# Dilated attention: turning queries and keys inside the next projection's last groups

## The chip, the cores and the metric

The kernel runs on one core of a Trainium2 chip. The metric is the device time of one execution in microseconds (us); lower is better. Three executions of the kernel before gave 2934.13, 2935.09 and 2937.26 us, so the median is 2935.09 us.

TensorE (PE) multiplies, VectorE (DVE) and ScalarE (ACT) do elementwise work, GpSimd (POOL) here splits weights, and SyncE (SP) issues the loads. Each engine has an instruction queue of its own, and the queues meet only at semaphores.

## The reference

Two transformer blocks in float32, on 512 tokens of 1024 features. The change lies in the dilated attention mixer of the second block alone: a projection to queries, keys and values for three patterns, a rotation of the first 16 features of each query and key head, a banded softmax attention per pattern, and a merge of the three by their log-denominators.

```
proj = (h @ w_in).reshape(B, S, 3, 3, 16, 64)          # pattern, q/k/v, head, feature
for g, (window, dil) in enumerate(((128, 1), (512, 4), (2048, 16))):
    q, k = partial_rotary(proj[:, :, g, 0]), partial_rotary(proj[:, :, g, 1])
    o, lse = dilated_band_attention(q, k, proj[:, :, g, 2], dil, window // dil)
o = softmax(lse over g) weighted sum of the three o;  return o @ w_out
```

## The kernel before

The engines' queues are written out by hand; no scheduler moves anything. The dilated stage is six cycles, v = 0 to 5: three patterns (g = v % 3) for each half of the 16 heads.

**Projection.** Queries, keys and values of a cycle are 512 x 512 each. `project(v, i)` computes one of 12 groups: i = 0 to 3 are the four token tiles of the queries, 4 to 7 of the keys, 8 to 11 of the values. A float32 product is made of three matmuls on split operands (`pass3`, L696 to L698: high by high, low by high, high by low), so a group is 2 halves of the contraction x 4 x 3 = 24 matmuls, and each half has a weight block of its own.

**Weights.** ACT makes a block's high part (`split_high`, L1365, 512 KB of weights), POOL the low part (`split_low`, L2458). There are two slots. The first half's slot is free when the first half of a kind's fourth group (i = 3, 7, 11) is done: PE raises `block_used`, ACT waits for it in `half_read` (in `empty_group`), and splits. The second half's slot is free when that group is done (`next_block`). PE waits for POOL in `block_ready`. I call the step from i = 3 to 4, 7 to 8 and 11 to the next cycle's 0 a weight change.

**Attention.** A cycle has 16 units of 2 heads (g = 0, v = 0 and 3) or 8 units of 4 heads. For unit u, PE computes `scores(u)`; DVE masks them and takes the maximum (L2313, L2319, L2320); ACT takes the exponential (L1669); PE turns the probabilities (`turn_probs`, L1153); ACT copies them out of PSUM (`copy`, L1663); PE multiplies by the values (`times_values`, L1166). PE's `unit(u)` is turn_probs(u), scores(u + 2), times_values(u - 1). ACT's `unit(u)` is the exponential of u and then the copy of u - 1.

**How they are mixed.** While cycle v attends, PE projects cycle v + 1. The table `units_after(v)` says how many units stand behind each of the 12 groups, and both PE and ACT read it. With 16 units a cycle has one to three behind each group; with 8 units it has 1, 0, 0, 2, 0, 0, 1, 2, 0, 0, 0, 2. On ACT only the first unit of a group stands ahead of `empty_group`, the second behind it.

**Between cycles.** DVE rotates queries and keys (`rotate`, L1803 to L1809) three units before the end. When all units are done, PE turns queries and keys by 8 x 4 transposes (L730) into two alternating PSUM banks, DVE copies each of the 8 chunks out (L2285), and then `scores(0)` of the next cycle starts (L1144). Cycle 0's turns stand behind its own 12 groups; cycle 5 has no projection beside it.

Of the kernel before, what the change touches and what calls it, by code (L numbers as in the profile page):

```python
# [28 lines left out]
P = 128  # L29
T = 512  # L30
NT = T // P
# [3 lines left out]
HH = 8  # L35
# [52 lines left out]
def two_blocks_kernel(nc, a):  # L88
    ctx = ExitStack()

    def at(name, kb, shape, dt=F32):
        return nc.alloc_sbuf_tensor_at(name, shape, dt, offset=int((kb + 16) * 1024))
# [124 lines left out]
    rot = at("rot", AR + 40, [P, 4, 8, 8, 8])  # L217
# [218 lines left out]

    def units_after(v):
        return [1, 1, 1, 2, 1, 1, 1, 2, 1, 1, 1, 3] if v % 3 == 0 else [1, 0, 0, 2, 0, 0, 1, 2, 0, 0, 0, 2]  # L440


    GATE_UNITS = [3] * 8
# [242 lines left out]
    def _(pe):  # L686
# [396 lines left out]
        phase_end(7)  # L1083
        phase_mark()

        def project(v, i):

            kind, t = divmod(i, NT)
            n, m = B_DIL + (v * 3 + kind) * 2, 12 * v + i
            if m >= 2:  # L1090
                pe.wait_ge(dl_evac, m - 1)
            for kh in range(2):
                if t == 0:
                    block_ready(n + kh)
                wh, wl = weights((n + kh) % 2, 4)
                for k in range(4):
                    sta = [tokens(x, 4 * kh + k, t, min(v % 3, 1)) for x in hh]
                    last = pass3(G[2 + m % 2][:, :], sta, (wh[:, k, :], wl[:, k, :]),
                                 kh + k == 0, kh == 1 and k == 3)
                if kh == 0 and t == NT - 1:  # L1100
                    last.then_inc(block_used, 1)
            last.then_inc(dl_out, 1)

        def first_two(c):

# [7 lines left out]
                    last.then_inc(dl_out, 1)  # L1113

        turn_norm(3, first_two)
        for i in range(2, 12):
            project(0, i)
        unit0 = 32
        for v in range(6):
            g = v % 3  # L1120
            pe.wait_ge(dl_rot, v + 1)
            if v:
                pe.wait_ge(at_copied, unit0)
            for kind in range(2):
                for m in range(4):
                    turn([qk[:, 4 * kind + t, m * P:(m + 1) * P] for t in range(NT)])
            pe.wait_ge(turn_free, chunk[0])
            pe.wait_ge(dl_evac, 12 * (v + 1))
            hu = 2 if g == 0 else 4
            per_tile = HH // hu  # L1130
            units = NT * per_tile
# [39 lines left out]
            def unit(u):  # L1171
                turn_probs(u)
                if u + 2 < units:
                    scores(u + 2)
                if u >= 1:
                    times_values(u - 1)

            scores(0)
            scores(1)
            u = 0  # L1180
            if v < 5:
                for i in range(12):
                    project(v + 1, i)
                    for _ in range(units_after(v)[i]):
                        unit(u)
                        u += 1
            while u < units:
                unit(u)
                u += 1
            times_values(units - 1)  # L1190
            unit0 += units
        phase_end(9)

# [160 lines left out]
    def _(act):  # L1354
# [298 lines left out]
        for v in range(6):  # L1653
            g = v % 3
            chunk[0] += 8
            hu = 2 if g == 0 else 4
            w = T // hu
            per_tile = HH // hu
            units = NT * per_tile

            def copy(u):
                act.wait_ge(at_turned, unit0 + u + 1)
                act.activation(dPT[:, u % 3, :], TB[u % 2][:, :], ACT.Copy).then_inc(at_copied, 1)  # L1663

            def unit(u):
                act.wait_ge(at_max, unit0 + u + 1)
                for e in range(hu):
                    col = HH * (u // per_tile) + first_head(u % per_tile, hu) + 2 * e
                    last = act.activation(dsc[:, u % 3, e * w:(e + 1) * w], dsc[:, u % 3, e * w:(e + 1) * w],  # L1669
                                          ACT.Exp, bias=nmx[:, col:col + 1], accum_out=rsum[:, col:col + 1])  # L1670
                last.then_inc(at_prob, 1)
                if u:
                    copy(u - 1)

            u = 0
            if v < 5:
# [109 lines left out]
    def _(dve):  # L1786
# [471 lines left out]
        phase_mark()  # L2258

        stored = [dl_stored0, dl_stored1]  # L2260
        def rotate(v):

            order = min(v % 3, 1)
            dve.wait_ge(dl_evac, 12 * v + 8)
            qv = qk[:, :, :].rearrange("p a (h d) -> p a h d", h=HH)
            x1, x2 = qv[:, :, :, 0:8], qv[:, :, :, 8:16]
            cos = cst[:, C_COS + 64 * order:C_COS + 64 * order + 64].rearrange("p (a f) -> p a f", f=8)\
                .unsqueeze(2).broadcast_to([P, 8, 8, 8])
            sin = cst[:, C_SIN + 64 * order:C_SIN + 64 * order + 64].rearrange("p (a f) -> p a f", f=8)\
                .unsqueeze(2).broadcast_to([P, 8, 8, 8])  # L2270
# [7 lines left out]
        rotate(0)  # L2278
        unit0 = 32
        for v in range(6):  # L2280
            g = v % 3
            for m in range(8):
                src = turned_chunk()
                dst = dqT[:, m, :] if m < 4 else dkT[:, m - 4, :]
                dve.tensor_copy(dst, src[:, :]).then_inc(turn_free, 1)  # L2285
            hu = 2 if g == 0 else 4
            w = T // hu
            per_tile = HH // hu
# [13 lines left out]
            for u in range(units):  # L2302
# [23 lines left out]
            tile_end(NT - 1)  # L2326

            dve.wait_ge(dl_ln, v + 1)
            add(lse[:, :, :], lse[:, :, :], mx[:, :].rearrange("p (t h) -> p t h", h=HH)).then_inc(dl_lse, 1)
# [273 lines left out]
```

## Time and profile before

| what | us |
|---|---|
| median of three executions | 2935.09 |
| the profiled execution itself | 2938.49 |
| its span in the trace | 2936.5 |
| PE busy (88% of the span) | 2591.9 |
| DVE, ACT, POOL busy | 1257.6, 970.6, 851.1 |

The times in the rows below are counted from the start of the span. The dilated stage's six cycles lie between about 1018 and 1625 us. A matmul's row shows its modelled duration, which overlaps the next one's; the distance from start to start is what a matmul costs. The granted clock is TensorE's, as a share of full speed; it has two levels, half (1.2 GHz) and full (2.4 GHz), and a value between them is a mean over a stretch.

### The profile page before, as it was taken

The numbers are of one execution on the slowest core, as the hardware profiler recorded it, in microseconds if no ns is written. First come the engines' busy times: TensorE is split into PE (matmuls) and PEld (weight loads), VectorE is DVE, ScalarE is ACT, GpSimd is POOL, SyncE is SP. The second block draws the span as 40 slices with busy tenths as digits, with TensorE's granted clock in tenths as the row PEclk, the third lists the DMA queues.
The fourth block names the chain that finished last, engine by engine and source line by source line (L and its number), as shares of the span: only waits on it lengthen the run. The fifth ranks groups of instructions, "written<-read, shape, count | busy, mean of one in ns | idle before, by whom it ended". The sixth has DMA issues, their size and how long they took to land.

```text
span 2936.5 us, 30199 instructions
## 1 busy us (share of the span) xinstructions
PE 2591.9 (88%) x11362; PEld 2033.7 (69%) x11362; DVE 1257.6 (43%) x1826; ACT 970.6 (33%) x1582; POOL 851.1 (29%) x328
## 2 busy tenths in 40 slices
PE   5997987599993899999998489999788999899997
PEld 4675666455552698878888378888575656688886
DVE  2285443688884223333324534233303335342423
ACT  3233322366662233433333132222322223332222
POOL 2321112134441321322222234344322111144443
PEclk9988878599996999999997699999888878799999
DMA  4411114399982211221111223322211100023321
GB/s 133 154 57 44 43 58 160 136 361 390 387 341 101 72 57 44 72 72 65 56 53 51 95 72 100 100 95 85 87 58 43 44 29 29 29 86 101 100 87 71
DMA packets 208824, 309.71 MB, mean 105 GB/s; under 512 B 23120, under 2 KB 138416, under 8 KB 199504
## 3 DMA queue, kind: packets, MB, share of 16 engines
q1 hardware_dynamic: 194800, 295.53, 29.1%
q0 software_dynamic: 7392, 12.70, 1.2%
q8 instruction: 73, 1.20, 0.2%
q10 hardware_dynamic: 6528, 0.03, 0.1%
q14 instruction: 31, 0.25, 0.0%
HBM read 296.58 MB, written 22.64 MB: 109 GB/s over the span
## 4 chain that ended last, share of the span: by engine, by line
issue 56%; PE 22%; POOL 11%; DVE 6%; DMA 2%; ACT 2%; POOLq 0%; SPq 0%; DVEq 0%; ACTq 0%; PEldq 0%
POOL w_low L2458 10%; PE bank L1057 4%; PE bank L696 3%; PE bank L697 3%; PE bank L698 3%; PE bank L1041 2%; PE bank L1036 2%; DMA w_ring<-in_w_gate 2%; DVE idx L1931 1%; DVE max L1930 1%; PE bank L901 1%; PE bank L883 1%; PE bank L832 1%; PE bank L730 1%; PE bank L1166 1%
## 5 line engine op out<-in xcount | busy, mean ns | idle before, releaser
L2458 POOL TENSOR_TENSOR w_low<-raw,w_high 128x2048 fp32r<-128x2048 f32 x149 | 683.6, 4590 | 1736.5 <-ACT w_high L1365 1736.5
L696 PE MATMUL bank<-h_high,w_high 128*128 128x512 f32 x1120 | 453.3, 405 | 18.0 <-DVE h_low L1823 8.2
L697 PE MATMUL bank<-h_low,w_high 128*128 128x512 f32 x1120 | 446.0, 398 | 0.0
L698 PE MATMUL bank<-h_high,w_low 128*128 128x512 f32 x1120 | 444.8, 397 | 0.0
L1365 ACT ACTIVATE w_high<-raw 128x2048 fp32r<-128x2048 f32 x149 | 284.5, 1910 | 342.9 <-PE bank L698 319.7
L696 PE MATMUL bank<-w_high,h_high 128*128 128x512 f32 (+1 forms) x832 | 346.1, 416 | 29.9 <-POOL w_low L2458 25.5
L697 PE MATMUL bank<-w_low,h_high 128*128 128x512 f32 (+1 forms) x832 | 332.1, 399 | 0.0
L698 PE MATMUL bank<-w_high,h_low 128*128 128x512 f32 (+1 forms) x832 | 331.2, 398 | 0.0
L696 PEld LDWEIGHTS bank<-h_high,w_high 128*128 128x128 f32 x1120 | 216.8, 194 | 69.8 <-DVE h_low L1823 10.7
L698 PEld LDWEIGHTS bank<-h_high,w_low 128*128 128x128 f32 x1120 | 216.2, 193 | 46.9
L696 PEld LDWEIGHTS bank<-w_high,h_high 128*128 128x128 f32 x832 | 209.2, 251 | 56.0 <-POOL w_low L2458 18.5
L697 PEld LDWEIGHTS bank<-h_low,w_high 128*128 128x128 f32 x1120 | 216.9, 194 | 43.8
L1809 DVE TENSOR_TENSOR act_low<-gu,act_high 128x512 f32 x44 | 200.2, 4551 | 77.4 <-ACT act_high L1715 77.4
L698 PEld LDWEIGHTS bank<-w_high,h_low 128*128 128x128 f32 x832 | 208.8, 251 | 18.5
L697 PEld LDWEIGHTS bank<-w_low,h_high 128*128 128x128 f32 x832 | 209.9, 252 | 16.5
L2097 DVE TENSOR_TENSOR up_low<-w_ring,up_high 128x2048 fp32r<-128x2048 f32 x70 | 160.2, 2290 | 39.9 <-ACT up_high L1569 36.9
L730 PE MATMUL bank<-cst,xn 128*128 128x128 f32 x224 | 46.2, 355 | 133.8 <-PEq L688 44.3
L1806 DVE TENSOR_TENSOR X<-bank,X 128x512 f32<-128x512 f32 x80 | 55.1, 688 | 235.2 <-PE bank L698 235.2
L1569 ACT ACTIVATE up_high<-w_ring 128x2048 fp32r<-128x2048 f32 x70 | 133.9, 1914 | 30.6 <-DMA w_ring<-in_w_gate 28.5
L2313 DVE SCALAR_TENSOR_TENSOR dsc<-bank,cst 128x512 f32<-128x512 f32 x64 | 44.0, 687 | 230.7 <-PE bank L1144 230.7
L696 PE MATMUL bank<-w_high,act_high 128*128 128x512 f32 x352 | 137.2, 390 | 2.5 <-POOL w_low L2458 2.5
L1712 ACT ACTIVATE silu<-bank 128x512 f32<-128x512 f32 x44 | 26.3, 598 | 337.7 <-PE bank L698 337.7
(316 smaller groups left out, 3802.3 us busy)
## 6 DMA issues: line engine op xcount, KB each, us to landing
raw<-in_ffn_w_gu SPq DMA_DIRECT2D x88, 512.0 KB, 4.5
raw<-in_a_w_in SPq DMA_DIRECT2D x72, 512.0 KB, 4.5
w_ring<-in_w_gate SPq DMA_DIRECT2D x35, 1024.0 KB, 8.7
w_ring<-in_w_up SPq DMA_DIRECT2D x35, 1024.0 KB, 10.9
w_ring<-in_w_down SPq DMA_DIRECT2D x35, 1024.0 KB, 7.2
raw<-in_ffn_w_down SPq DMA_DIRECT2D x40, 512.0 KB, 4.6
raw<-in_w_in SPq DMA_DIRECT2D x34, 512.0 KB, 4.4
raw<-in_b_w_in SPq DMA_DIRECT2D x24, 512.0 KB, 4.4
```

Of the source, the lines that this page charges most:

```text
L696: pe.matmul(out, sta[0], mov[0], start=start, stop=False)
L697: pe.matmul(out, sta[0], mov[1], start=False, stop=False)
L698: return pe.matmul(out, sta[1], mov[0], start=False, stop=stop)
L730: last = pe.transpose(TB[m % 2][:, t * P:(t + 1) * P], src, ident)
L1036: pe.matmul(G[b][:, :], xt[:, b, k, :], up_high[:, b, k, :], start=(k == 0), stop=False)
L1041: last = pe.matmul(G[b][:, :], xt[:, b, k, :], up_low[:, b, k, :], start=False, stop=(k == KD - 1))
L1057: last = pe.matmul(G[2 + half][0:R, :], het[:, c, :], w[:, c, 512 * half:512 * half + 512], start=(c == 0), stop=(c == 1))
L1365: act.activation(w_high[:, slot, :], raw[:, slot, :], ACT.Copy).then_inc(high_done, 1)
L1569: act.activation(up_high[:, b, :, FE * q:FE * q + FE], ring[:, q, :].rearrange("p (k n) -> p k n", k=KD), ACT.Copy).then_inc(m_high, 1)
L1809: return dve.tensor_tensor(out=out, in0=x, in1=y, op=ALU.subtract)
L2097: dve.tensor_tensor(out=up_low[:, b, :, FE * q:FE * q + FE], in0=ring[:, q, :].rearrange("p (k n) -> p k n", k=KD), in1=up_high[:, b, :, F ...
L2458: pool.tensor_tensor(out=w_low[:, slot, :], in0=raw[:, slot, :], in1=w_high[:, slot, :].bitcast(F32), op=ALU.subtract).then_inc(low_done, 1)
```

## The change

`units_after` becomes zero units behind group 0 and two (16 units) or one (8 units) behind each of the groups 1 to 8. Group 0 of the next projection moves ahead of `scores(0)`. The last product with the values stands between the halves of group 9. Queries and keys are turned one chunk at a time inside groups 9, 10 and 11: two chunks behind 9, one between the halves of 10 and two behind it, and the same for 11. In the first cycle, which has no units beside it, this is so for its own groups 9 to 11. DVE rotates queries and keys apart, with a buffer of half the size: the queries behind the unit after the middle one, the keys behind the last unit; its copies of the turned chunks follow `tile_end`, and the log-denominators come behind them. On ACT all units of a group now stand ahead of that group's `empty_group` and `next_block`.

```diff
     def units_after(v):
-        return [1, 1, 1, 2, 1, 1, 1, 2, 1, 1, 1, 3] if v % 3 == 0 else [1, 0, 0, 2, 0, 0, 1, 2, 0, 0, 0, 2]
+        return [0] + [2 if v % 3 == 0 else 1] * 8
+
+    QK_TURNS = [(0, 0), (1, 0), (0, 1), (1, 1), (0, 2), (1, 2), (0, 3), (1, 3)]
+    TURNS_AFTER = {9: (0, 2), 10: (1, 2), 11: (1, 2)}
...
-        def project(v, i):
+        def project(v, i, between=None):
...
                 if kh == 0 and t == NT - 1:
                     last.then_inc(block_used, 1)
+                if kh == 0 and between:
+                    between()
             last.then_inc(dl_out, 1)
+
+        def turn_qk(v, j):
+            kind, m = QK_TURNS[j]
+            pe.wait_ge(dl_rot, 2 * v + 1 + kind)
+            turn([qk[:, 4 * kind + t, m * P:(m + 1) * P] for t in range(NT)])
...
-        for i in range(2, 12):
+        for i in range(2, 8):
             project(0, i)
+        project_values(0, 8)
         unit0 = 32
         for v in range(6):
             g = v % 3
-            pe.wait_ge(dl_rot, v + 1)
-            if v:
-                pe.wait_ge(at_copied, unit0)
-            for kind in range(2):
-                for m in range(4):
-                    turn([qk[:, 4 * kind + t, m * P:(m + 1) * P] for t in range(NT)])
-            pe.wait_ge(turn_free, chunk[0])
-            pe.wait_ge(dl_evac, 12 * (v + 1))
...
+            if v < 5:
+                project(v + 1, 0)
+            pe.wait_ge(turn_free, chunk[0])
+            pe.wait_ge(dl_evac, 12 * (v + 1))
             scores(0)
             scores(1)
             u = 0
             if v < 5:
-                for i in range(12):
+                for i in range(1, 9):
                     project(v + 1, i)
                     for _ in range(units_after(v)[i]):
                         unit(u)
                         u += 1
-            while u < units:
-                unit(u)
-                u += 1
-            times_values(units - 1)
+
+                def values_end():
+                    times_values(units - 1)
+                    pe.wait_ge(at_copied, unit0 + units)
+                project_values(v + 1, 9, values_end)
...
# ScalarE
-                for i in range(12):
-
-                    for c in range(max(units_after(v)[i], 1)):
-                        if units_after(v)[i]:
-                            unit(u)
-                            u += 1
-                        if c == 0:
-                            empty_group(v + 1, i)
-                        if c == min(1, units_after(v)[i] - 1) or units_after(v)[i] == 0:
-                            next_block(v + 1, i)
+                for i in range(9):
+                    for _ in range(units_after(v)[i]):
+                        unit(u)
+                        u += 1
+                    empty_group(v + 1, i)
+                    next_block(v + 1, i)
...
             copy(units - 1)
+            if v < 5:
+                for i in range(9, 12):
+                    empty_group(v + 1, i)
+                    next_block(v + 1, i)
...
# VectorE
-                if u == units - 3 and v < 5:
-                    rotate(v + 1)
+                if u == units // 2 + 1 and v < 5:
+                    rotate(v + 1, 0)
+            if v < 5:
+                rotate(v + 1, 1)
             tile_end(NT - 1)
+            if v < 5:
+                copy_turned()
```

**ACT, first cycle, the weight change behind group 3.** Names: dsc are the scores, dPT the turned probabilities, qk the projected queries and keys, w_high and raw the weights. Before:

```order
L1669 ACTIVATE dsc,rsum<-dsc,nmx 128x256 [waits at_max]
L1669 ACTIVATE dsc,rsum<-dsc,nmx 128x256
L1663 ACTIVATE dPT<-bank 128x512 [waits at_turned]
L1365 ACTIVATE w_high<-raw 128x2048 [waits raw1,block_used]
L1643 ACTIVATE qk<-bank 128x512 [waits dl_out]
L1669 ACTIVATE dsc,rsum<-dsc,nmx 128x256 [waits at_max]
L1669 ACTIVATE dsc,rsum<-dsc,nmx 128x256
L1663 ACTIVATE dPT<-bank 128x512 [waits at_turned]
L1365 ACTIVATE w_high<-raw 128x2048 [waits raw0]
```

After (the same weight split is the seventh row):

```order
L1702 ACTIVATE dsc,rsum<-dsc,nmx 128x256 [waits at_max]
L1702 ACTIVATE dsc,rsum<-dsc,nmx 128x256
L1696 ACTIVATE dPT<-bank 128x512 [waits at_turned]
L1702 ACTIVATE dsc,rsum<-dsc,nmx 128x256 [waits at_max]
L1702 ACTIVATE dsc,rsum<-dsc,nmx 128x256
L1696 ACTIVATE dPT<-bank 128x512 [waits at_turned]
L1398 ACTIVATE w_high<-raw 128x2048 [waits raw1,block_used]
L1676 ACTIVATE qk<-bank 128x512 [waits dl_out]
L1398 ACTIVATE w_high<-raw 128x2048 [waits raw0]
```

Ahead of the split that waits for `block_used` there is now a second unit, and its copy (the row above the split) waits for `at_turned` of unit 4, which PE turns only behind group 3; before, the copy there was that of unit 2.

**PE, between the first projection and the first cycle.** Before, from the last of eight turns on:

```order
L730 MATMUL bank<-cst,qk 128x128 [waits turn_free]
L730 MATMUL bank<-cst,qk 128x128 x3
L1144 MATMUL bank<-dkT,dqT 128x128 [waits dl_evac,turn_free]
L1144 MATMUL bank<-dkT,dqT 128x128 x7
L696 MATMUL bank<-w_high,h_high 128x512 [waits low_done,dl_evac]
```

After, from the end of the last group on:

```order
L703 MATMUL bank<-w_high,h_low 128x512
L735 MATMUL bank<-cst,qk 128x128 [waits turn_free,dl_rot]
L735 MATMUL bank<-cst,qk 128x128 x3
L735 MATMUL bank<-cst,qk 128x128 [waits turn_free,dl_rot]
L735 MATMUL bank<-cst,qk 128x128 x3
L701 MATMUL bank<-w_high,h_high 128x512 [waits low_done,dl_evac]
L702 MATMUL bank<-w_low,h_high 128x512
```

Two of the eight turns stand behind the last group and the others ahead of it; the next projection's first group, which waits for `low_done`, follows at once, where `scores(0)` and seven more turns stood between.

**DVE, end of the first cycle.** Before, three units ahead of the end (rot holds the rotation's products):

```order
L2320 TENSOR_SCALAR nmx<-mx 128x2 [waits dve_step]
L2293 RECIPROCAL rinv<-rsum 128x8 [waits at_out]
L1803 TENSOR_TENSOR xn<-bank,rinv 128x512 [waits dve_step]
L1803 TENSOR_TENSOR rot<-qk,cst 128x512 [waits dl_evac]
L1803 TENSOR_TENSOR rot<-qk,cst 128x512 x3
L1809 TENSOR_TENSOR qk<-rot 128x64x8 [waits dve_step]
L1806 TENSOR_TENSOR qk<-rot 128x64x8
L2313 SCALAR_TENSOR_TENSOR dsc<-bank,cst 128x512 [waits at_turned,at_scores]
```

After, the last unit and what follows it:

```order
L2350 SCALAR_TENSOR_TENSOR dsc<-bank,cst 128x512 [waits at_turned,at_scores]
L2356 TENSOR_REDUCE mx<-dsc 128x2 [waits at_read]
L2357 TENSOR_SCALAR nmx<-mx 128x2 [waits dve_step]
L1836 TENSOR_TENSOR rot<-qk,cst 128x256 [waits dl_evac]
L1836 TENSOR_TENSOR rot<-qk,cst 128x256 x3
L1842 TENSOR_TENSOR qk<-rot 128x32x8 [waits dve_step]
L1839 TENSOR_TENSOR qk<-rot 128x32x8
L2330 RECIPROCAL rinv<-rsum 128x8 [waits at_out,dl_rot]
L1836 TENSOR_TENSOR xn<-bank,rinv 128x512 [waits dve_step]
L2315 COPY dqT<-bank 128x512 [waits turned]
```

The rotation shown is that of the keys alone, at half the size and behind the last unit; the copies of turned chunks follow without the log-denominators between.

## Rows read from the trace of the kernel before

**Rows 1.** Timeline of PE: start us, us, engine, line, operation [idle before <-releaser]; cycle starts.

```profile
1018.11 1.03 PE L730 MATMUL bank<-cst,qk 128*128 128x128 f32 x8
...
1024.41 1.71 PE L1144 MATMUL bank<-dkT,dqT 64*128 64x128 f32 x16 [0.78 <-DVE dkT L2285]
...
1150.35 1.71 PE L1144 MATMUL bank<-dkT,dqT 64*128 64x128 f32 x16 [0.79 <-DVE dkT L2285]
...
1254.41 1.71 PE L1144 MATMUL bank<-dkT,dqT 64*128 64x128 f32 x16 [0.78 <-DVE dkT L2285]
...
1356.18 1.71 PE L1144 MATMUL bank<-dkT,dqT 64*128 64x128 f32 x16 [0.78 <-DVE dkT L2285]
...
1481.91 1.71 PE L1144 MATMUL bank<-dkT,dqT 64*128 64x128 f32 x16 [0.78 <-DVE dkT L2285]
...
1585.90 1.71 PE L1144 MATMUL bank<-dkT,dqT 64*128 64x128 f32 x16 [0.94 <-DVE dkT L2285]
```

**Rows 2.** Timeline of PE: one unit and one group, first cycle.

```profile
1076.34 0.60 PE L1153 MATMUL bank<-cst,dsc 128*128 128x128 f32 x4
1076.87 1.16 PE L1144 MATMUL bank<-dkT,dqT 64*128 64x128 f32 x8
1077.95 1.10 PE L1166 MATMUL bank<-dV,dPT 128*128 128x64 f32 x8
1078.87 0.60 PE L696 MATMUL bank<-w_high,h_high 128*128 128x512 f32 x1
...
1084.71 0.60 PE L1153 MATMUL bank<-cst,dsc 128*128 128x128 f32 x4
```

**Rows 3.** Timeline of PE after its longest wait in the stage.

```profile
994.00 0.77 PE L696 MATMUL bank<-w_high,h_high 128*128 128x512 f32 x1 [3.98 <-POOL w_low L2458]
...
998.15 0.39 PE L698 MATMUL bank<-w_high,h_low 128*128 128x512 f32 x1
```

**Rows 4.** Windows: us; busy PE, PEld, DVE, ACT, POOL; granted clock; DMA share; GB/s.

```profile
1132.00:1150.00 18.00, 14.32 (x71) 12.41 (x70) 9.32 (x15) 8.22 (x15) 7.26 (x3) 0.62 0.36 117
```

**Rows 5.** Timeline of ACT, POOL and PE where weights change, first cycle.

```profile
1053.53 1.91 ACT L1365 ACTIVATE w_high<-raw 128x2048 fp32r<-128x2048 f32 x1 [3.50 <-PE bank L698]
...
1055.52 4.55 POOL L2458 TENSOR_TENSOR w_low<-raw,w_high 128x2048 fp32r<-128x2048 f32 x1 [28.91 <-ACT w_high L1365]
...
1056.14 0.60 PE L1153 MATMUL bank<-cst,dsc 128*128 128x128 f32 x4
...
1060.28 4.58 POOL L2458 TENSOR_TENSOR w_low<-raw,w_high 128x2048 fp32r<-128x2048 f32 x1 [0.21 <-ACT w_high L1365]
...
1064.92 0.63 PE L696 MATMUL bank<-w_high,h_high 128*128 128x512 f32 x1 [0.50 <-POOL w_low L2458]
...
1067.96 0.60 PE L1153 MATMUL bank<-cst,dsc 128*128 128x128 f32 x4
```

**Rows 6.** Timeline of PE: one turn between projection matmuls, the stage before.

```profile
941.86 0.60 PE L730 MATMUL bank<-cst,xn 128*128 128x128 f32 x4
942.21 0.48 PE L696 MATMUL bank<-w_high,h_high 128*128 128x512 f32 x1
```

**Rows 7.** Timeline of ACT: a copy that waited for the turn on PE.

```profile
1139.52 0.60 ACT L1663 ACTIVATE dPT<-bank 128x512 f32<-128x512 f32 x1 [0.73 <-PE bank L1153]
```

**Rows 8.** Timeline of POOL and PE where weights change, second cycle.

```profile
1176.01 4.53 POOL L2458 TENSOR_TENSOR w_low<-raw,w_high 128x2048 fp32r<-128x2048 f32 x1 [31.02 <-ACT w_high L1365]
...
1176.62 0.60 PE L1153 MATMUL bank<-cst,dsc 128*128 128x128 f32 x4
...
1185.93 0.63 PE L696 MATMUL bank<-w_high,h_high 128*128 128x512 f32 x1 [1.03 <-POOL w_low L2458]
```

**Rows 9.** Timeline of POOL and DVE: splits beside a rotation, and one rotation alone.

```profile
989.34 9.50 POOL L2458 TENSOR_TENSOR w_low<-raw,w_high 128x2048 fp32r<-128x2048 f32 x2 [18.70 <-ACT w_high L1365]
990.69 9.89 DVE L1803 TENSOR_TENSOR rot<-qk,cst 128x512 f32<-128x512 f32 x4 [41.26 <-ACT qk L1643]
...
1125.23 2.48 DVE L1803 TENSOR_TENSOR rot<-qk,cst 128x512 f32<-128x512 f32 x4
```

More of the change, by code:

```diff
@@ L216, in two_blocks_kernel @@
     dV = at("dV", AR + 64, [P, 2, NT, HALF])
-    rot = at("rot", AR + 40, [P, 4, 8, 8, 8])
+    rot = at("rot", AR + 40, [P, 4, 4, 8, 8])
     dsc = at("dsc", AR + 48, [P, 3, T])
@@ L1101, in project, with project_values, turn_some, middle @@
                     last.then_inc(block_used, 1)
+                if kh == 0 and between:
+                    between()
             last.then_inc(dl_out, 1)
+        def turn_qk(v, j):
+            kind, m = QK_TURNS[j]
+            pe.wait_ge(dl_rot, 2 * v + 1 + kind)
+            turn([qk[:, 4 * kind + t, m * P:(m + 1) * P] for t in range(NT)])
+        def project_values(v, first, between=None):
+            j = 0
+            for i in range(first, 12):
+                half, whole = TURNS_AFTER.get(i, (0, 0))
+                def turn_some(n):
+                    nonlocal j
+                    for _ in range(n):
+                        turn_qk(v, j)
+                        j += 1
+                def middle(half=half):
+                    if between and i == first:
+                        between()
+                    turn_some(half)
+                project(v, i, middle)
+                turn_some(whole)
         def first_two(c):
@@ L1186, in _ @@
                         u += 1
-            while u < units:
-                unit(u)
-                u += 1
-            times_values(units - 1)
+                def values_end():
+                    times_values(units - 1)
+                    pe.wait_ge(at_copied, unit0 + units)
+                project_values(v + 1, 9, values_end)
+            else:
+                for u in range(units):
+                    unit(u)
+                times_values(units - 1)
             unit0 += units
@@ L1676, in _ @@
             if v < 5:
-                for i in range(12):
-                    for c in range(max(units_after(v)[i], 1)):
-                        if units_after(v)[i]:
-                            unit(u)
-                            u += 1
-                        if c == 0:
-                            empty_group(v + 1, i)
-                        if c == min(1, units_after(v)[i] - 1) or units_after(v)[i] == 0:
-                            next_block(v + 1, i)
+                for i in range(9):
+                    for _ in range(units_after(v)[i]):
+                        unit(u)
+                        u += 1
+                    empty_group(v + 1, i)
+                    next_block(v + 1, i)
             while u < units:
@@ L2260, in _, with rotate @@
         stored = [dl_stored0, dl_stored1]
-        def rotate(v):
+        def rotate(v, kind):
             order = min(v % 3, 1)
-            dve.wait_ge(dl_evac, 12 * v + 8)
-            qv = qk[:, :, :].rearrange("p a (h d) -> p a h d", h=HH)
+            dve.wait_ge(dl_evac, 12 * v + 4 * (kind + 1))
+            qv = qk[:, 4 * kind:4 * kind + 4, :].rearrange("p a (h d) -> p a h d", h=HH)
             x1, x2 = qv[:, :, :, 0:8], qv[:, :, :, 8:16]
[L2267 to L2270, printed above, removed]
+            cos = cst[:, C_COS + 64 * order:C_COS + 64 * order + 32].rearrange("p (a f) -> p a f", f=8)\
+                .unsqueeze(2).broadcast_to([P, 4, 8, 8])
+            sin = cst[:, C_SIN + 64 * order:C_SIN + 64 * order + 32].rearrange("p (a f) -> p a f", f=8)\
+                .unsqueeze(2).broadcast_to([P, 4, 8, 8])
             mul(rot[:, 0], x1, cos)
@@ L2276, in rotate, with copy_turned @@
             add(x2, rot[:, 2], rot[:, 3]).then_inc(dl_rot, 1)
-        rotate(0)
+            dve.wait_ge(dl_rot, 2 * v + kind + 1)
+        def copy_turned():
+            for kind, m in QK_TURNS:
+                src = turned_chunk()
+                dve.tensor_copy([dqT, dkT][kind][:, m, :], src[:, :]).then_inc(turn_free, 1)
+        rotate(0, 0)
+        rotate(0, 1)
+        copy_turned()
         unit0 = 32
@@ L2281, in _ @@
             g = v % 3
[L2282 to L2285, printed above, removed]
             hu = 2 if g == 0 else 4
@@ L2323, in _ @@
                     tile_end(t - 1)
[L2324 to L2325 removed]
+                if u == units // 2 + 1 and v < 5:
+                    rotate(v + 1, 0)
+            if v < 5:
+                rotate(v + 1, 1)
             tile_end(NT - 1)
+            if v < 5:
+                copy_turned()
             dve.wait_ge(dl_ln, v + 1)
```

## The prediction

> **What bounds the stage now.** I read the busy time by engine first: PE leads with 88% of the span, so the timeline of PE says what a cycle is made of. The starts of `scores(0)` [rows 1] give the cycles of v = 0 to 4: 125.9, 104.1, 101.8, 125.7 and 104.0 us, and 6.3 us from the first turn to the first cycle. PE's start-to-start distances [rows 2] give the prices. A unit takes 78.87 - 76.34 = 2.53 us, of which its scores take 1.08 (77.95 - 76.87), so a cycle's last two units, which issue no scores, cost 1.45 each. A group takes 5.84 from its first matmul to the next turn, 2.92 a half; 0.2 of the 5.84 is the restart, a first matmul of 0.60 against 0.39 in a run [rows 2, 3].
>
> With these, the cycle v = 0 should last 1.7 (scores 0 and 1, [rows 1]) + 12 x 5.84 + 14 x 2.53 + 2 x 1.45 = 110.1 us. It lasts 125.9. The other 15.8 us are two weight changes and the end of the cycle: last units waiting for ACT, then eight turns alternating with eight copies on DVE. There the granted clock is 0.62, a mean of its two levels, where PE was busy 14.3 of 18 us with pauses between [rows 4]. For v = 1 the same sum with 6 + 2 units gives 1.7 + 70.1 + 15.2 + 2.9 = 89.9 of 104.1: 14.2 us.
>
> **The weight change** is what I look at hardest. ACT starts the first split at 1053.53, POOL 1.99 us later, POOL takes 4.55 per block, and PE starts the second half of the new group 0.06 after POOL ends (1060.28 + 4.58 = 64.86, 64.92) [rows 5]. With POOL's two blocks back to back that is 1.99 + 9.10 + 0.06 = 11.15 us from the start of the first split to the second half, whatever PE does meanwhile; the next turn follows 3.04 later (67.96 - 64.92). The first split cannot start before `block_used`, half a group ahead of the group's end. PE hides the chain only with work that stands inside it. Before, two units stood there: from 1056.14 to 67.96 is 11.8 where 2 x 2.53 + 5.84 = 10.9 were needed, so a change cost 0.9. Behind group 11 the whole end of the cycle covered it.
>
> **What the change does, part by part.**
>
> *Turns.* A turn between projection matmuls costs PE 0.35 (42.21 - 41.86), and the restart behind it [rows 6]; the upper bound is the 0.53 that four transposes take ahead of scores [rows 2]. I take 0.4, by the row of the same kind: five turns in groups 9 and 10 are 2.0, and the two groups with four restarts 2 x 5.64 + 4 x 0.2 = 12.1. DVE's copies lie beside the halves. Below zero is excluded, since the transposes stay.
>
> *Change behind group 11.* It now has inside it one turn, half a group, two turns and half of the next group 0. From the start of group 11: 2.92 to the half, 0.2 to ACT's start, 11.15, and 2.9 for the last half: 17.2 us for both groups with their three turns. Unhindered they would be 2 x 5.84 + 1.2 + 0.2 = 13.1, so it costs 4.1 in wait. This happens five times.
>
> *Changes behind 3 and 7, cycles with 16 units.* ACT now does both units of a group ahead of `empty_group`. The second unit's copy waits for a turn that PE makes only behind that very group, so the split no longer starts at the half but at the group's end + 0.60 (turn) + 0.60 (copy, [rows 7]) = 1.2. Then 11.15 and 3.04: 15.4 instead of the 10.9 needed, a wait of 4.5 each.
>
> *The same, cycles with 8 units.* One unit ahead: its copy is of a turn one group earlier, so ACT is free at the half. POOL starts 0.61 ahead of the group's end (1176.01, 1176.62) [rows 8], so the second half starts at 9.10 + 0.06 - 0.61 = 8.55 and the next turn at 11.6. Inside stands one unit: behind group 3 that is 8.4 of work, a wait of 3.2; behind group 7 the unit has no scores left, 7.3, a wait of 4.3.
>
> *DVE.* Each half of the rotation is half of the work. The queries' half stands where POOL is idle. The keys' half behind group 7 meets the splits: a full rotation's four products took 9.89 us beside them and 2.48 alone, and the pair of blocks took 9.50 instead of 9.10 [rows 9]. I take half of that, 0.2 per change behind 7, in the three cycles with 8 units; with 16 the last unit comes late enough. The ends are 0 and 0.7 (one product ahead of a split). Late keys cost nothing: their turn comes two groups later. The Trainium skill (SBUF — State Buffer, "Who interferes with whom") says that a DVE instruction with two SBUF inputs and a GpSimd one share a port pair, and that whichever issues first holds it while the other blocks. The trace agrees for DVE, whose products waited (9.89); POOL also lost 0.4, so a product got in between. Were POOL always first, the sum would be 0.6 less.
>
> *Log-denominators, stores, loads.* They move behind the copies on DVE and behind group 11 on ACT; POOL's stores come after its splits as before. Their queues have the whole of the next group 0 to finish. Queued behind ACT's late copy are the split, which is counted, and the emptying of group 3, needed two groups later. SP's loads follow POOL and have a whole kind's time. Cost nothing, unless POOL itself gets later.
>
> **The sum.**
> - v = 0: 1.7 + 8 x 5.84 + 14 x 2.53 + 2 x 1.45 + 0.9 (last values) + 12.1 + 2.0 + 17.2 + 2 x 4.5 = 127.9, against 125.9: +2.0. v = 3: against 125.7, +2.2.
> - v = 1: 1.7 + 46.7 + 6 x 2.53 + 2.9 + 0.9 + 12.1 + 2.0 + 17.2 + 3.2 + 4.5 = 106.4, against 104.1: +2.3. v = 2 has groups that are shorter before and after: +2.3 as well.
> - v = 4 has no change behind 11 and no next group: in place of 17.2 stand one group with its restarts (6.0), three turns (1.2) and a last wait of 0.8 [rows 1], 8.0. So 97.2, against 104.0: -6.8.
> - First turns: 6.3 go. Turns of 2.0, restarts of 0.4 and 17.2 come, less the 5.6 of group 11 that was there before: 14.0, so +7.7.
>
> Together 2.0 + 2.2 + 2.3 + 2.3 - 6.8 + 7.7 = +9.7. The profiled execution took 2938.5, so it would take 2948.2; the median lies 3.4 below it: 2935.1 + 9.7 = 2944.8, say **2945 us**.
>
> **What I left at zero: the clock.** After the longest wait, 3.98 us, the next twelve matmuls began within 4.15 us (994.00 to 998.15) where a warm half takes 2.92 in all, the first of them at half clock [rows 3]. That fell into the wait for the second block, which came anyway, and cost nothing. Behind the wait of 0.5 a half took 3.04, at full clock [rows 5]. The new waits of 1.5 to 2.7 lie between; both neighbours cost nothing, so I take zero. The other end: 1.5 us at each of 15 changes if the half clock falls on the second half, +22. Below zero there is nothing left: the half clock at the ends of cycles [rows 4] is gone from the sum already.
>
> **Rivals.**
> 1. *ACT's order does not matter* (chance 0.15). If the second unit's copy were ready by the half of the group, the four changes with two units cost 0.9 as before, 3.6 less each: 14.4 less, 2931, within 0.2%. For it: that is what two units cost now. Against: the copy waits for a turn that stands behind the group on PE.
> 2. *The change behind group 11 is covered* (0.10), the case on the other side. If the splits there end before PE needs them, five waits of 4.1 go: -20.5, 2924.5. It decides as soon as the chain of 11.15 us is under 7.1. For it: PE never waited there before. Against: the row of 3.98 us is a change with no units inside, and three turns add only 1.2.
> 3. *Clock* (0.15). The new waits drop the clock and half of it falls on matmuls that nothing hides: +11 on top, 2956.
> 4. My forecast (0.60), with an own spread of 5 us for the turn's price, the port and the restarts.
>
> A difference of 0.2% is 5.9 us, about what a measurement of this kernel can tell from none. In my forecast's case 8 of 10 lie above that: 0.48, and the clock's case adds 0.15: slower 0.63. Within: 0.12 + 0.13 = 0.25. Faster: 0.12, from rival 2 and the edge of rival 1. The range from 2930 to 2957 leaves out rival 2 and the top of the clock's.
>
> **What would show it.** Right: PE waits for POOL's w_low at each change, in 15 places, about 55 us in all; behind group 3 of v = 0 the first half waits about 2.5 us and POOL starts about 3.2 us behind the group's end; turns stand between projection matmuls without a wait for DVE; cycles of about 127 and 106 us, and full clock through the ends of cycles. Wrong: ACT's split at 3 us ahead of the group's end in v = 0; no wait behind group 11; turns that wait for DVE's copies (about 0.7 each); or long stretches of half clock.

## The result, and the profile after

The changed kernel took 2945.15 us (median of six executions, 2942.64 to 2949.81), the kernel before 2934.61 beside it (six, 2930.76 to 2939.58). The ratio is 1.0037, with a 95% interval of 1.0024 to 1.0050: slower by 7 to 15 us. The forecast was 2945.0. The total is right; two of its terms were wrong in opposite directions, and one experiment below shows that I had left a wait of the kernel before unexplained.

The profiled execution is the quickest of the six (2942.64, span 2940.8), while that of the kernel before lay 3.9 above its median. PE's timeline has these rows where [rows 1, 3] stood before: the last weight wait of the first projection, the six starts of `scores(0)`, and the last product of the stage.

```profile
991.99 0.77 PE L701 MATMUL bank<-w_high,h_high 128*128 128x512 f32 x1 [3.98 <-POOL w_low L2499]
...
1029.87 1.71 PE L1168 MATMUL bank<-dkT,dqT 64*128 64x128 f32 x16
...
1156.52 1.71 PE L1168 MATMUL bank<-dkT,dqT 64*128 64x128 f32 x16
...
1261.65 1.71 PE L1168 MATMUL bank<-dkT,dqT 64*128 64x128 f32 x16
...
1364.13 1.71 PE L1168 MATMUL bank<-dkT,dqT 64*128 64x128 f32 x16
...
1490.81 1.71 PE L1168 MATMUL bank<-dkT,dqT 64*128 64x128 f32 x16
...
1587.07 1.71 PE L1168 MATMUL bank<-dkT,dqT 64*128 64x128 f32 x16 [0.95 <-DVE dkT L2315]
...
1626.34 1.96 PE L1190 MATMUL bank<-dV,dPT 128*128 128x64 f32 x16
```

In the kernel before, the row of the last product is this one:

```profile
1620.01 3.51 PE L1166 MATMUL bank<-dV,dPT 128*128 128x64 f32 x16
```

The same 16 matmuls lasted 3.51 us at the half clock there and 1.96 at the full clock in this trace of the changed kernel (granted clock 0.50 and 1.00 in the 2 us from their start). Of all eleven traces eight show about 3.5 us for it and three about 2.0, whatever the edit, so this piece stands apart below. Distances between those rows, in us:

| stretch | before | after | measured | predicted |
|---|---|---|---|---|
| last weight wait of the first projection to cycle 0 | 30.41 | 37.88 | +7.5 | +7.7 |
| cycle 0 | 125.94 | 126.65 | +0.7 | +2.0 |
| cycle 1 | 104.06 | 105.13 | +1.1 | +2.3 |
| cycle 2 | 101.77 | 102.48 | +0.7 | +2.3 |
| cycle 3 | 125.73 | 126.68 | +1.0 | +2.2 |
| cycle 4 | 103.99 | 96.26 | -7.7 | -6.8 |
| cycle 5, to the start of its last product | 34.11 | 39.27 | +5.2 | 0 |
| the last product | 3.51 | 1.96 | -1.6 | 0 |
| sum | | | +6.8 | +9.7 |
| sum without the last product | | | +8.3 | +9.7 |

The two profiled executions differ by only 4.2 us (2942.64 and 2938.49): outside these stretches the one of after was 2.6 quicker (its wait at 991.99 stood 2.0 earlier already).

PE's waits by who ended them show the trade. The kernel before, from 960 to 1640 us (in total, times, longest):

```profile
PE bank L696 <- POOL w_low L2458: 17.6, 13, 4.0
PE bank L1153 <- ACT dsc L1669: 12.7, 8, 2.8
```

The changed kernel:

```profile
PE bank L701 <- POOL w_low L2499: 48.8, 24, 4.0
PE bank L1177 <- ACT dsc L1702: 7.4, 1, 7.4
```

Of the waits for ACT one of 7.4 us is left; waits for POOL's split of the weights have nearly tripled. About 8.3 us of them, three waits in the first projection, stand in both kernels; without these it is 9.3 us before and 40.5 after, at the 15 places that the prediction named. It had said about 55 us; part of the rest shows as first halves at a lower clock (below). The granted clock at the end of the first cycle, 0.62 in [rows 4], is now at the full level:

```profile
1124.00:1158.00 34.00, 30.29 (x156) 29.13 (x155) 10.18 (x12) 8.56 (x10) 9.91 (x3) 1.00 0.19 63
```

**The weight change behind group 3, first cycle.** ACT, POOL and PE of the changed kernel, to be read against [rows 5]:

```profile
1058.35 0.60 PE L1177 MATMUL bank<-cst,dsc 128*128 128x128 f32 x4
...
1058.99 0.60 ACT L1696 ACTIVATE dPT<-bank 128x512 f32<-128x512 f32 x1 [4.54 <-PE bank L1177]
1059.48 1.90 ACT L1398 ACTIVATE w_high<-raw 128x2048 fp32r<-128x2048 f32 x1
...
1061.46 9.05 POOL L2499 TENSOR_TENSOR w_low<-raw,w_high 128x2048 fp32r<-128x2048 f32 x2 [34.80 <-ACT w_high L1398]
...
1066.13 0.67 PE L701 MATMUL bank<-w_high,h_high 128*128 128x512 f32 x1 [2.49 <-POOL w_low L2499]
...
1073.61 0.60 PE L1177 MATMUL bank<-cst,dsc 128*128 128x128 f32 x4
```

ACT stands 4.54 us before the copy of a turn that PE makes only behind the group; the split follows at +1.1, POOL starts at +3.1, the next turn is 15.26 after the last. The prediction had 1.2, 3.2 and 15.4, and 2.5 for the wait of the first half, which is 2.49. Around the start of cycle 1, the first with 8 units, PE waits here, behind group 11 and then behind groups 3 and 7:

```profile
1148.94 0.60 PE L701 MATMUL bank<-w_high,h_high 128*128 128x512 f32 x1 [2.46 <-POOL w_low L2499]
...
1153.37 0.62 PE L701 MATMUL bank<-w_high,h_high 128*128 128x512 f32 x1 [1.25 <-POOL w_low L2499]
...
1183.95 0.60 PE L701 MATMUL bank<-w_high,h_high 128*128 128x512 f32 x1 [1.34 <-POOL w_low L2499]
...
1188.39 0.63 PE L701 MATMUL bank<-w_high,h_high 128*128 128x512 f32 x1 [1.25 <-POOL w_low L2499]
...
1220.61 0.79 PE L701 MATMUL bank<-w_high,h_high 128*128 128x512 f32 x1 [2.62 <-POOL w_low L2499]
```

The first two rows are the change behind group 11 ahead of cycle 1. Two waits there make 3.7 us (predicted 4.1); the two behind group 3 make 2.6 (3.2), and the first one behind group 7 is 2.62.

**The start of cycle 5**, which the prediction had at no cost:

```profile
1583.90 9.00 POOL L2499 TENSOR_TENSOR w_low<-raw,w_high 128x2048 fp32r<-128x2048 f32 x2 [24.40 <-ACT w_high L1398]
...
1589.26 3.69 DVE L1839 TENSOR_TENSOR lse<-lse,mx 128x32 f32<-128x32 f32 x1 [2.24 <-ACT lse L1727]
...
1596.21 1.11 PE L1177 MATMUL bank<-cst,dsc 128*128 128x128 f32 x4 [7.43 <-ACT dsc L1702]
```

The addition of the maxima to the log-denominators starts beside POOL's two blocks and ends 0.05 us after them. Behind it in DVE's queue stands the first unit of cycle 5, whose scores PE had begun at 1587.07 and whose masking starts at 1592.88. The same wait of PE in the kernel before:

```profile
1590.44 0.66 PE L1153 MATMUL bank<-cst,dsc 128*128 128x128 f32 x4 [2.83 <-ACT dsc L1669]
```

### The profile page after: what moved, and what is told of

It is laid out like the page before. It is cut to its first block, busy times and chain, and to the rows that moved or that the text cites. A ratio compares the mean times of both kernels' runs of the same rounds, so it can differ in the third digit from the quotient of the medians.

```text
span 2940.8 us, 30284 instructions
## 1 busy us (share of the span) xinstructions
PE 2581.1 (88%) x11362; PEld 2022.0 (69%) x11362; DVE 1295.4 (44%) x1862; ACT 973.1 (33%) x1582; POOL 843.9 (29%) x328
## 4 chain that ended last, share of the span: by engine, by line
issue 55%; PE 22%; POOL 12%; DVE 6%; ACT 2%; DMA 2%; POOLq 0%; SPq 0%; DVEq 0%; ACTq 0%; PEldq 0%
POOL w_low L2499 12%; PE bank L1062 4%; PE bank L701 3%; PE bank L703 3%; PE bank L702 3%; PE bank L1046 2%; PE bank L1041 2%; DMA w_ring<-in_w_gate 1%; DVE idx L1964 1%; DVE max L1963 1%; PE bank L906 1%; PE bank L888 1%; PE bank L837 1%; PE bank L1026 1%; PE bank L735 1%
## 5 line engine op out<-in xcount | busy, mean ns | idle before, releaser
L701 PE MATMUL bank<-w_high,h_high 128*128 128x512 f32 (+1 forms) x832 | 359.6, 432 | 60.9 <-POOL w_low L2499 56.7
L703 PE MATMUL bank<-w_high,act_low 128*128 128x512 f32 x352 | 136.9, 389 | 0.0
```

The lines of the kernel that those rows point to most:

```text
L701: pe.matmul(out, sta[0], mov[0], start=start, stop=False)
L703: return pe.matmul(out, sta[1], mov[0], start=False, stop=stop)
```

## The experiments

Each edit is made on the changed kernel unless said. Ratios are to the kernel before, run on the same chip; the changed kernel's is 1.0037. Cycle 5 is counted to the start of its last product: 34.11 us in the kernel before, 39.27 in the changed one.

| run | ratio (95%) | cycles 0 to 4 in its trace | cycle 5 |
|---|---|---|---|
| e1_act_order | 0.9988 (0.9979 to 0.9997) | 120.66, 105.94, 102.52, 120.64, 96.23 | 39.32 |
| e2_units_table | 1.0016 (1.0007 to 1.0025) | 126.65, 103.29, 101.24, 126.69, 94.33 | 39.31 |
| e3_turns_late | 1.0007 (0.9998 to 1.0016) | 125.85, 103.63, 102.05, 125.65, 96.20 | 39.32 |
| e4_lse_early | 1.0030 (1.0019 to 1.0042) | 127.67, 105.19, 102.53, 127.24, 96.26 | 37.77 |
| e6_no_nmx | 1.0022 (1.0011 to 1.0034) | 126.85, 105.99, 102.50, 127.65, 96.24 | 34.52 |
| e5_four_edits | 0.9937 (0.9924 to 0.9951) | 119.10, 100.65, 98.37, 119.13, 93.25 | 37.78 |
| e7_all | 0.9924 (0.9906 to 0.9942) | 119.15, 101.97, 98.39, 119.14, 93.29 | 34.52 |
| e8_all_turns0 | 0.9923 (0.9906 to 0.9939) | 118.14, 101.17, 98.75, 118.15, 94.47 | 34.52 |
| e9_before_no_nmx | 0.9953 (0.9939 to 0.9966) | 119.89, 104.06, 101.72, 120.79, 103.54 | 34.52 |

**ACT's order** (e1_act_order).

```diff
-                    for _ in range(units_after(v)[i]):
-                        unit(u)
-                        u += 1
-                    empty_group(v + 1, i)
-                    next_block(v + 1, i)
+                    n = units_after(v)[i]
+                    first = 1 if True else n
+                    for c in range(max(n, 1)):
+                        if n:
+                            unit(u)
+                            u += 1
+                        if c == max(min(first, n) - 1, 0):
+                            empty_group(v + 1, i)
+                        if c == max(min(max(first, 2), n) - 1, 0):
+                            next_block(v + 1, i)
```

Behind a group with two units the order is now: a unit, `empty_group`, a unit, `next_block`.

> Only ScalarE's order goes back to the kernel before's: behind a group with two units, unit(u), empty_group, unit(u + 1), next_block. Theory A (the split starts late because the second unit's copy waits for a turn behind the group): in v = 0 and 3 the distance from the turn behind group 3 (and 7) to the next group's first turn goes from 15.26 us to about 11.8 us, 3.5 less at each of four changes, so about 14 us less than the changed kernel's 2945.1: 2931. Theory B (POOL's two blocks alone set the change, whoever starts them): the waits stay and the time stays within 3 us of 2945.

Its rows for the change shown above:

```profile
1062.74 4.55 POOL L2504 TENSOR_TENSOR w_low<-raw,w_high 128x2048 fp32r<-128x2048 f32 x1 [31.25 <-ACT w_high L1398]
...
1063.37 0.60 PE L1177 MATMUL bank<-cst,dsc 128*128 128x128 f32 x4
...
1075.18 0.60 PE L1177 MATMUL bank<-cst,dsc 128*128 128x128 f32 x4
```

POOL starts 0.63 ahead of the group's end, and turn to turn is 11.81 us, 3.45 less. Cycles 0 and 3 lose 6.0 each, so 12 us, and the ratio falls by 0.0049, 14 us. Theory A holds, and the prediction's first rival falls. With this one edit the change is 0.1% faster than before in place of 0.4% slower.

**Units where weights change** (e2_units_table), in cycles with 8 units:

```diff
-        return [0] + [2 if v % 3 == 0 else 1] * 8
+        return [0] + [2] * 8 if v % 3 == 0 else [0, 1, 1, 2, 0, 1, 0, 3, 0]
```

with ACT's second unit behind `empty_group` in these cycles.

> Only the cycles with 8 units: behind groups 1 to 8 stand 1, 1, 2, 0, 1, 0, 3, 0 units in place of one each, and ScalarE does the second unit behind empty_group there, as the kernel before did. Theory A (what counts is the work of PE inside a change): in v = 1, 2 and 4 the waits for w_low behind groups 3 (1.34 + 1.25 us) and 7 (2.62 + 0.25 us and a half at the lower clock) fall below 1 us each, 2 and 3 us less per cycle, three cycles: 14 less at most, about 11 us less after the last units' own waits, 2934. Theory B (the waits only move, to units that wait for ScalarE because three of them stand together): under 4 us less, 2941 or more.

```profile
1190.47 0.63 PE L701 MATMUL bank<-w_high,h_high 128*128 128x512 f32 x1 [1.03 <-POOL w_low L2504]
...
1219.37 1.12 PE L1177 MATMUL bank<-cst,dsc 128*128 128x128 f32 x4 [2.20 <-ACT dsc L1702]
```

Behind group 3, 2.6 us of wait became 1.03. Behind group 7 the wait for POOL went, and the third unit waits 2.20 for ACT instead, whose exponential stands behind the second split. The cycles lose 1.8, 1.2 and 1.9, 5 us; the ratio says 6. Half of A, and half B: the size was off.

**Turns where PE waits** (e3_turns_late), for the projections of v = 0 to 4:

```diff
     TURNS_AFTER = {9: (0, 2), 10: (1, 2), 11: (1, 2)}
+    TURNS_LATE = {10: (0, 2), 11: (0, 6)}
...
-                half, whole = TURNS_AFTER.get(i, (0, 0))
+                half, whole = (TURNS_LATE if v < 5 else TURNS_AFTER).get(i, (0, 0))
```

> Only the places of the turns, for the projections of v = 0 to 4: two chunks behind group 10 and six behind group 11, in place of 2, 3 and 3 in groups 9, 10 and 11 (the last projection, which has no weights of its own stage behind it, stays). Theory A (the wait for w_low behind group 11, 2.46 + 1.25 us, is free room): five turns of 0.4 us and their restarts vanish into it, 1.5 to 2.2 us less at each of five places, 8 to 11 less: 2934 to 2937. Theory B (six turns in a row are paced by VectorE's copies, 0.7 us each or more, and fill the wait and a piece beyond): 0 to 3 us less, 2942 to 2945.

```profile
1147.12 1.23 PE L736 MATMUL bank<-cst,qk 128*128 128x128 f32 x8 [0.44 <-DVE dqT L2316]
...
1154.15 0.63 PE L702 MATMUL bank<-w_high,h_high 128*128 128x512 f32 x1 [1.24 <-POOL w_low L2500]
```

Six turns fill the wait for the first block to the end, paced a little by the copies (0.44, and 0.28 two turns later); the wait for the second block stays at 1.24. The trace gives 1.4, 0.8, 1.5, 0.4 and 1.0 us at the five places, 5.2 in all, between the two theories. The ratio (0.0030 lower, 9 us) lies nearer A, but its interval, some 5 us either way, holds 5.2 as well. Cycle 4, where nothing was moved, kept its length.

**The log-denominators early** (e4_lse_early), for v = 4: ACT's logarithm ahead of groups 9 to 11, DVE's addition ahead of the copies.

```diff
-            if v < 5:
+            if v < 4:
                 copy_turned()
             dve.wait_ge(dl_ln, v + 1)
             add(lse[:, :, :], lse[:, :, :], mx[:, :].rearrange("p (t h) -> p t h", h=HH)).then_inc(dl_lse, 1)
+            if v == 4:
+                copy_turned()
```

> Only for v = 4: ScalarE takes the logarithm ahead of groups 9 to 11, and VectorE adds the maxima to it ahead of its copies of the turned chunks. Theory A (cycle 5 starts 3.6 us late because this addition, with two operands in SBUF, waits from 1589.26 to 1592.95 for POOL's splits, with the first units of cycle 5 queued behind it): PE's wait of 7.43 us at the start of cycle 5 falls to about 3.5 us, and the time by about 3.7 us, to 2941.5. Theory B (the first units are late for another reason, the first exponential's table load or the splits themselves): the wait stays near 7 us and the time within 1 us of 2945.1.

```profile
1589.45 9.00 POOL L2505 TENSOR_TENSOR w_low<-raw,w_high 128x2048 fp32r<-128x2048 f32 x2 [24.41 <-ACT w_high L1398]
...
1594.54 0.69 DVE L2360 TENSOR_REDUCE mx<-dsc 128x4 f32<-128x512 f32 x1
1595.26 3.22 DVE L2361 TENSOR_SCALAR nmx<-mx 128x4 f32<-128x4 f32 x1
...
1600.21 1.12 PE L1177 MATMUL bank<-cst,dsc 128*128 128x128 f32 x4 [5.89 <-ACT dsc L1702]
```

Neither theory. The addition is out of the way, and the next operation that POOL can hold takes its place: the negation of four maxima, 0.17 us alone, lasts 3.22, to the end of POOL's blocks. PE's wait falls only from 7.43 to 5.89, and cycle 5 to the start of its last product from 39.27 to 37.77, 1.5 us each. The ratio, 1.0030, cannot tell so little: its interval holds the changed kernel's 1.0037.

**No negation** (e6_no_nmx), with the edit above: DVE makes the masked scores with the opposite sign, so that their minimum is already the exponential's bias.

```diff
-                                         scalar=SCALE, in1=cst[:, m0:m0 + w].unsqueeze(1).broadcast_to([P, hu, w]),
-                                         op0=ALU.mult, op1=ALU.add).then_inc(at_read, 1)
+                                         scalar=-SCALE, in1=cst[:, m0:m0 + w].unsqueeze(1).broadcast_to([P, hu, w]),
+                                         op0=ALU.mult, op1=ALU.subtract).then_inc(at_read, 1)
...
-                step(dve.tensor_reduce(out=mx[:, cols], in_=view, axis=AXX, op=ALU.max))
-                dve.tensor_scalar(nmx[:, cols], mx[:, cols], -1.0, None, ALU.mult)\
-                   .then_inc(at_max, 1)
+                dve.tensor_reduce(out=nmx[:, cols], in_=view, axis=AXX, op=ALU.min).then_inc(at_max, 1)
```

ACT's exponential gets `scale=-1.0`, and the bias is subtracted from the logarithm.

> The logarithm early for v = 4 as in the run before it, and VectorE takes no negation any more: the masked scores are made with the opposite sign, their minimum is the exponential's bias, ScalarE applies scale -1. Theory A (in the run with the early logarithm the first unit's negation took the addition's place behind POOL's splits, 1595.26 to 1598.48, so PE still waited 5.9 us): with no operation left that waits for POOL, PE's wait at the start of cycle 5 falls to 2.8 us as in the kernel before, cycle 5 lasts 37.6 us in place of 41.2, and the time is 3 to 5 us below the changed kernel's, ratio to before about 1.0025. Theory B (masking and maximum are held as well while POOL splits): the wait stays above 5 us and the time stays.

```profile
1593.05 1.11 PE L1177 MATMUL bank<-cst,dsc 128*128 128x128 f32 x4 [2.63 <-ACT dsc L1702]
```

Theory A: the wait is 2.63, cycle 5 takes 34.52 to its last product, 0.4 above the kernel before, and the ratio is 1.0022. That settles nearly all of the 5.2 us of cycle 5: masking and minimum ran at their 0.69 us beside the splits, and only the addition and the negation had been held. The Trainium skill (SBUF — State Buffer, "Who interferes with whom") states both halves: an instruction with two SBUF inputs contends with a GpSimd one that reads SBUF, a `tensor_scalar` in a two-port mode contends with GpSimd too, and `tensor_reduce` never does on trn2. The trace agrees: 3.69 and 3.22 against 0.69; in which mode the negation ran, it doesn't show.

**All edits, and two turns inside the next group 0** (e7_all, e8_all_turns0). The second has this beside the rest:

```diff
-    TURNS_LATE = {10: (0, 2), 11: (0, 6)}
+    TURNS_LATE = {11: (0, 6)}
...
-                project(v + 1, 0)
+                project(v + 1, 0, lambda: [turn_qk(v, j) for j in (6, 7)])
```

> All four edits that were tried apart, and no negation: ScalarE's order, the 8-unit table, the late turns, the early logarithm for v = 4. If the gains add up by the traces: 12 (order) + 5 (table) + 5 (turns) + 3 (cycle 5) = 25 us below the changed kernel, 1.0037 - 0.0085 = 0.995 of before, about 2921 us. If they share the same waits (the table and the order both fill the changes behind 3 and 7, though in different cycles): 15 to 18 us, 2928.

> The same as the run with all edits, but with no turn behind group 10: six chunks behind group 11 and two between the halves of the next group 0, where PE waits 1.25 us for the second block (projections of v = 0 to 4). If that wait is free room, two turns of 0.4 and 0.2 of restart go, 1 us at each of five places: 5 us less than the run with all edits, about 2916. If the copies on VectorE pace them (1.0 for two turns) or the turns push the second half: 0 to 1 us less.

The gains add up: 2912.44 us against 2936.03 on that chip, ratio 0.9924, which is 33 us below the changed kernel's 1.0037. By the traces 25 were expected; the four ratios apart add to 34. The two further turns are worth 1.8 us ahead of cycle 0 and 1.0, 0.8, -0.4 and 1.0 in cycles 0 to 3, cycle 4 is 1.2 longer, and the ratio can't tell the two kernels apart (0.9923). PE's waits in the second, from the first projection to cycle 5:

```profile
PE bank L702 <- POOL w_low L2509: 15.4, 14, 4.0
PE bank L1178 <- ACT dsc L1703: 10.0, 6, 2.6
```

Of the 48.8 us of waits for POOL 15.4 are left, two of them (3.97 and 3.98) in the first projection; the three units that stand together wait for ACT.

**What the negation is worth in either order** (e5_four_edits, e9_before_no_nmx). The first is the run with all edits but with the negation kept; the second is the kernel before without it.

> ScalarE's order, the 8-unit table, the late turns and the early logarithm for v = 4, with VectorE's negation as in the changed kernel. If the negation matters only at the start of cycle 5, where POOL's splits hold it: PE waits 5.9 us there in place of 2.6, all else as in the run with all edits, so about 3.3 us more than that run, ratio about 0.9935. If the negation also delays units beside every pair of splits: more, 0.995 or above.

> The kernel before with one edit: no negation on VectorE, as in the run with all edits. If the gain of that run over the kernel before comes from the order of the work: within 2 us of before, ratio 0.9993 to 1.0003, since no unit of the kernel before waits for a negation held by POOL. If the negation was what it gained by: 10 us or more below before, 0.9965.

The first came as expected: 0.9937, 4 us above the run with all edits. The two intervals overlap, so the trace has to say it: cycle 5 is 3.26 us longer (37.78 against 34.52), and nothing else is longer beyond 0.1. The second was a plain miss: 0.9953, 14 us below the kernel before by one edit. The end of the kernel before's first cycle, as a timeline of POOL, DVE and PE, and as a window (columns as in [rows 4]):

```profile
1129.38 4.52 POOL L2458 TENSOR_TENSOR w_low<-raw,w_high 128x2048 fp32r<-128x2048 f32 x1 [27.60 <-ACT w_high L1365]
...
1130.40 3.53 DVE L2320 TENSOR_SCALAR nmx<-mx 128x2 f32<-128x2 f32 x1
...
1135.11 1.12 PE L1153 MATMUL bank<-cst,dsc 128*128 128x128 f32 x4 [2.39 <-ACT dsc L1669]
...
1135.28 0.17 DVE L2320 TENSOR_SCALAR nmx<-mx 128x2 f32<-128x2 f32 x1
```

```profile
1130.00:1152.00 22.00, 17.97 (x102) 15.65 (x100) 12.04 (x17) 8.82 (x16) 9.26 (x3) 0.69 0.30 97
```

The same place of e9_before_no_nmx, in the same views:

```profile
1132.95 0.69 DVE L2319 TENSOR_REDUCE nmx<-dsc 128x2 f32<-128x512 f32 x1
...
1135.83 0.61 PE L1153 MATMUL bank<-cst,dsc 128*128 128x128 f32 x4
```

```profile
1127.00:1149.00 22.00, 18.84 (x130) 16.80 (x129) 13.65 (x24) 10.78 (x18) 9.92 (x3) 1.00 0.30 97
```

In the kernel before, the last but one unit's negation lasted 3.53 us, to the end of POOL's block (1129.38 to 1133.90), where the last unit's took 0.17; ACT's exponential, the second split and PE's last units all came late behind it, and the granted clock was 0.69 there against 1.00. Cycles 0 and 3 shorten by 6.1 and 4.9 us without it; cycles 1 and 2 keep their length, and cycle 4 loses 0.45. It is the place that counts: from the start of cycle 0 to the turn behind group 11 the two kernels take the same 105.60 and 105.61 us, though behind group 7 a negation of the kernel before lasted 3.69 (at 1098.12). So 6 of the 15.8 us that the prediction put down to weight changes and the end of cycle 0, which the changed order does away with too, came from one instruction of 0.17 us. With no negation in either, the changed order (with the early logarithm) stands at 1.0022 against 0.9953, some 20 us slower, and the corrected order some 8 faster (0.9924 against 0.9953; each to before on its own chip, and these two intervals just overlap).

## Why the prediction was right, and where it was wrong

- *Weight changes with 16 units*: mechanism and size right (15.26 us, predicted 15.4), shown by undoing ACT's order alone.
- *Weight changes with 8 units*: right too. From turn to turn, cycle 1 of the changed kernel takes 11.55 us behind group 3 and 11.73 behind group 7; predicted 11.6 for both. The waits alone are shorter, 2.6 for 3.2 and 2.62 + 0.25 for 4.3; behind group 7 the first half itself was drawn out at a lower clock (granted 0.68 from 1220.61 to 1225.20).
- *The change behind group 11*: 3.7 of wait against 4.1, and 17.5 us from the start of group 11 to `scores(0)` against 17.2, so the second rival (a change that is covered) fell; that the wait is free room is shown by the turns moved into it, which took up its first part.
- *Turns*: between matmuls; the waits show none of them waiting for DVE, as predicted. The end of cycles runs at full clock, as predicted.
- **The sum of a cycle failed by 1.2 us.** I multiplied the full unit's 2.53 by all units with scores and added 0.9 for the last product; but `unit(0)` has no product. These rows show it: the first two units take 4.20 (1041.57 - 1037.37), not 5.06, and the last two, without scores, 1.28 and 1.25 instead of 1.45 each.

```profile
1037.37 0.60 PE L1177 MATMUL bank<-cst,dsc 128*128 128x128 f32 x4
...
1041.57 0.61 PE L701 MATMUL bank<-w_high,h_high 128*128 128x512 f32 x1
...
1121.67 0.60 PE L1177 MATMUL bank<-cst,dsc 128*128 128x128 f32 x4
...
1122.95 0.61 PE L1177 MATMUL bank<-cst,dsc 128*128 128x128 f32 x4
...
1124.20 0.60 PE L701 MATMUL bank<-w_high,h_high 128*128 128x512 f32 x1
```

  0.86 + 0.37 is 1.2 per cycle, and over five cycles 6 us too much in a forecast of +9.7. The table shows it: the five cycles came 0.9 to 1.6 us below their forecasts.
- **"Log-denominators ... cost nothing" failed.** I named group 0 of the next projection as the cover; ahead of cycle 5 there is none, and the splits of the weights that follow the stage run there. It cost 5.2 us to the start of the last product. The two errors, 6 too much and 5 too little, nearly cancel, which is luck and no merit of the sum.
- **"Last units waiting for ACT"**, I wrote of the end of the kernel before's cycles, and left it there. I had the row that a product of the rotation is held by POOL [rows 9], and did not look at who held ACT's input.
- *Clock at zero*: a stretch at the half clock follows the wait behind group 3 of cycle 0. In the profiled execution it fell on the first half of the next group (granted clock 0.57 from 1066 to 1070 us), which had to wait for the second block anyway, but it does not in every one. 4 us of the second half of that group, of the changed kernel and then of e4_lse_early (columns as in [rows 4]), and below them PE's rows of the latter:

```profile
1070.00:1074.00 4.00, 4.00 (x20) 3.86 (x18) 0.54 (x1) 1.09 (x4) 0.51 (x1) 1.00 0.68 210
```

```profile
1074.00:1078.00 4.00, 4.00 (x15) 3.55 (x14) 0.40 (x1) 1.09 (x4) 0.37 (x1) 0.74 0.74 208
```

```profile
1069.99 0.78 PE L701 MATMUL bank<-w_high,h_high 128*128 128x512 f32 x1 [2.49 <-POOL w_low L2505]
...
1078.46 0.60 PE L1177 MATMUL bank<-cst,dsc 128*128 128x128 f32 x4
```

  The same group takes 8.47 us there (7.48 in the profiled execution of the changed kernel), and cycle 0 is 1.0 longer. Such stretches and the last product's clock (1.6 us) are a part of what lies between the stage's +6.8 in one pair of traces and the ratio's +11; how much over all executions is open, and it wasn't tried apart. So the third rival, the clock, is not ruled out as a part of the total.

## What to carry to other kernels

A wait at the end of a stage has an owner behind the engine that the profile names: follow it to the first instruction that lasts longer than its twins. Before work is moved to cover a tail, ask what made the tail, and count a loop's first and last turn apart from the others. On an engine that runs its queue in order, the place of an instruction that waits for a late result (a copy of a turn, a logarithm) is a cost of everything queued behind it.

## What was not expected of the hardware

A negation of 128x4 or 128x2 elements, which takes 0.17 us alone, took 3.22 and 3.53 us beside POOL's split of 128x2048, each time to the end of POOL's instruction, while reductions and masked scores from PSUM beside it kept 0.69. PE's waits do not name POOL for this: there it appears as PE waiting for ACT.
